# First layer's head norms in two sets, with most of the scale spreads between the input products

**Profile.** The page is one execution under the profiler, slowest core; times in us unless marked ns, Lnnn a source line. Parts: engine busy times, 40 slices in busy tenths (PEclk is TensorE's granted clock), DMA queues, the critical chain, the costliest instruction groups (busy, mean ns, idle before and its releaser), DMA issues.

```text
span 2437.8 us, 37784 instructions
## 1 busy us (share of the span) xinstructions
PE 2364.8 (97%) x14538; PEld 2238.3 (92%) x14538; DVE 1152.4 (47%) x2144; ACT 674.6 (28%) x1247; POOL 596.1 (24%) x413
## 2 busy tenths in 40 slices
PE   5999999999999999999999998899999999999999
PEld 5898755899999999999999997699999999999999
DVE  7213377245454455554455133415555445445554
ACT  6211277242211112222225222514222221112221
POOL 3111033342212122222224121333222221212221
PEclk9998799999999999999999998899999999999999
DMA  5213000111111111111111112011111111111112
GB/s 202 86 44 139 5 1 1 29 44 61 44 43 35 42 47 48 52 52 52 43 35 51 44 44 95 4 43 35 52 53 52 52 43 43 35 42 44 50 52 84
DMA packets 36288, 123.29 MB, mean 51 GB/s; under 512 B 5264, under 2 KB 9968, under 8 KB 34896
## 3 DMA queue, kind: packets, MB, share of 16 engines
q1 hardware_dynamic: 26208, 95.43, 12.7%
q10 hardware_dynamic: 10000, 26.76, 2.9%
HBM read 115.57 MB, written 8.63 MB: 51 GB/s over the span
## 4 chain that ended last, share of the span: by engine, by line
PE 87%; DVE 5%; issue 4%; ACT 2%; POOL 1%; ACTq 0%; DMA 0%; DVEq 0%; POOLq 0%
PE ps L449 26%; PE ps L450 26%; PE ps L451 25%; PE ps L645 2%; DVE h_lo L1258 2%; PE ps L672 2%; PE ps L578 1%; PE ps L659 1%; PE ps L610 1%; ACT s_exp L1014 1%; DVE z L1645 1%; PE ps L722 1%; PE ps L560 1%; ACT p_t L850 0%; DVE s_exp L1424 0%
## 5 line engine op out<-in xcount | busy, mean ns | idle before, releaser
L449 PE MATMUL ps<-h_hi,w_hi 128*128 128x352 f32 x3120 | 1012.7, 325 | 14.9 <-DVE h_lo L1258 5.6
L450 PE MATMUL ps<-h_lo,w_hi 128*128 128x352 f32 x3120 | 1001.5, 321 | 0.0
L451 PE MATMUL ps<-h_hi,w_lo 128*128 128x352 f32 x3120 | 1000.7, 321 | 0.0
L356 POOL TENSOR_TENSOR w_lo<-raw,w_hi 128x1024 fp32r<-128x1024 f32 x138 | 345.1, 2502 | 1497.3 <-ACT w_hi L850 1497.3
L449 PEld LDWEIGHTS ps<-h_hi,w_hi 128*128 128x128 f32 x3120 | 586.3, 188 | 36.5 <-issue 22.3
L450 PEld LDWEIGHTS ps<-h_lo,w_hi 128*128 128x128 f32 x3120 | 587.2, 188 | 0.0
L451 PEld LDWEIGHTS ps<-h_hi,w_lo 128*128 128x128 f32 x3120 | 585.9, 188 | 0.0
L1565 DVE TENSOR_TENSOR x<-x,ps 128x352 f32<-128x352 f32 x528 | 270.7, 519 | 173.9 <-PE ps L451 173.1
L449 PE MATMUL ps<-g_hi,d_hi 128*128 128x352 f32 x1056 | 340.4, 322 | 3.5 <-DVE g_lo L1558 3.5
L450 PE MATMUL ps<-g_lo,d_hi 128*128 128x352 f32 x1056 | 339.9, 322 | 0.0
L451 PE MATMUL ps<-g_hi,d_lo 128*128 128x352 f32 x1056 | 339.7, 322 | 0.0
(11 more groups left out here) (175 smaller groups left out, 1897.0 us busy)
## 6 DMA issues: line engine op xcount, KB each, us to landing
raw<-in_w SPq DMA_DIRECT2D x182, 512.0 KB, 3.6
x<-in_x_t ACTq DMA_DIRECT2D x4, 1056.0 KB, 10.0
out_y<-x ACTq DMA_DIRECT2D x8, 528.0 KB
s_mk<-in_s_mk ACTq DMA_DIRECT2D x2, 2048.0 KB, 9.5
s_mv<-in_s_mv ACTq DMA_DIRECT2D x2, 2048.0 KB, 14.6
mem_x<-in_mem_t ACTq DMA_DIRECT2D x1, 1024.0 KB, 7.0
s_k<-in_s_k ACTq DMA_DIRECT2D x2, 512.0 KB, 4.4
s_v<-in_s_v ACTq DMA_DIRECT2D x1, 1024.0 KB, 17.1
```

The source lines that it names most:

```text
L356: pool.tensor_tensor(lo, raw[:, slot], hi.bitcast(F32), ALU.subtract).then_inc(prepped, 1)
L449: pe.matmul(out, a, hi_x(k), start=(first and n == 0), stop=False)
L450: pe.matmul(out, a, lo_x(k), start=False, stop=False)
L451: ins = pe.matmul(out, b, hi_x(k), start=False, stop=(last and n == len(ks) - 1))
```

**Starting point.**

| | before |
|---|---|
| time, median of 3 | 2444.57 us (2442.19 to 2445.79) |
| span of the profiled execution | 2437.8 us |
| TensorE busy | 2364.8 us (97%) |
| VectorE busy | 1152.4 us (47%) |
| ScalarE busy | 674.6 us (28%) |
| GpSimd busy | 596.1 us (24%) |
| mean granted clock of TensorE | 0.980 |

**Reference program.**

```python
h = rms_norm(x, p['norm1_g'][i])
z = h @ p['w_in_a'][a]
q, k, v, xq = jnp.split(z, [A_Q, A_Q + A_KV, A_Q + 2 * A_KV], axis=-1)
q = rms_norm(q.reshape(n, t, A_HEADS, HEAD_DIM), p['q_norm_a'][a])
k = rms_norm(k.reshape(n, t, A_KV_HEADS, HEAD_DIM), p['k_norm_a'][a])
v = v.reshape(n, t, A_KV_HEADS, HEAD_DIM)
...
xq = rms_norm(xq.reshape(n, t, X_HEADS, HEAD_DIM), p['xq_norm'][i])
xo = memory_attention(xq, mk, mv)
```

**Patch.** The statistics run one unit behind instead of two. They come in two sets, tiles 0 to 5 and tiles 6 to 9, each with its own root and reciprocal. Spreads 0 to 17 (tiles 0 to 5) stand in units 8 to 10: for each chunk one in the middle of its products and one behind them, all through bank 7. The second set's reciprocal is made in unit 11. Spread 18 stands in the middle of the last chunk of unit 11, and 19 and 20 behind it. Spreads 21 to 29 follow after the last unit, with the five steps of the transposes of v between them. The diff:

```diff
--- before.py
+++ after.py
@@ -88,7 +88,22 @@
 
 def spreads_a():
 
-    return [(q // NCH, q % NCH, 1 + q % 5, q - 4 if q >= 5 else None) for q in range(30)]
+    out = [(q // NCH, q % NCH, 7, q if q else None) for q in range(18)]
+    banks = [1, 2, 3, 4, 5]
+    for q in range(18, 30):
+        p = q - 18
+        out.append((q // NCH, q % NCH, 7 if p == 0 else banks[(p - 1) % 5], 18 if p == 0 else q - 4 if p >= 6 else None))
+    return out
+
+
+def spreads_at(u, c):
+
+    if 8 <= u < 11:
+        q = 6 * (u - 8) + 2 * c
+        return [q], [q + 1]
+    if u == 11 and c == 2:
+        return [18], [19, 20]
+    return [], []
 
 
 def spread_b(q):
@@ -451,7 +466,7 @@
                     ins = pe.matmul(out, b, hi_x(k), start=False, stop=(last and n == len(ks) - 1))
                 return ins
 
-            def unit(n, r, slot, w=None, early=None, after=None):
+            def unit(n, r, slot, w=None, early=None, after=None, mid=None):
 
 
 
@@ -465,6 +480,8 @@
                     t0 = c * CH
                     landed = None if w is None else \
                         (lambda k: pe.wait_ge(h_ready, KD * NCH * w + piece_index(w, c, k) + 1))
+                    if mid is not None:
+                        landed = lambda k: mid(c) if k == KD // 2 else None
                     products(ps[:, 3 * slot + c, 0:CH],
                              lambda k: w_hi[:, slot, k * P:(k + 1) * P], lambda k: w_lo[:, slot, k * P:(k + 1) * P],
                              lambda k: h_hi[:, k, t0:t0 + CH], lambda k: h_lo[:, k, t0:t0 + CH],
@@ -555,12 +572,39 @@
 
                 idx = tiles.index(t)
                 pe.wait_ge(m["z_sq"], idx + 1)
+                if l == 0 and idx == 6:
+
+                    pe.wait_ge(m["z_root"], 1)
                 zs = z_sq if l == 0 else z_sq1
                 for c in range(NCH):
                     mm = pe.matmul(ps[32 * c:32 * c + 32, 6, 0:CH], sel[:, sel_of(l, t), :],
-                                   zs[:, idx % 2, c * CH:(c + 1) * CH], start=(idx == 0),
-                                   stop=(idx == len(tiles) - 1), skip_group_check=True)
+                                   zs[:, idx % 2, c * CH:(c + 1) * CH], start=(idx == 0 or l == 0 and idx == 6),
+                                   stop=(idx == len(tiles) - 1 or l == 0 and idx == 5), skip_group_check=True)
                 mm.then_inc(m["z_stat"], 1)
+
+            def spread_a(q):
+                s_i, c, bank, need = spreads_a()[q]
+                pe.wait_ge(mx[0]["z_rstd"], 1 if q < 18 else 2)
+                if need is not None:
+                    pe.wait_ge(mx[0]["z_normed"], need)
+                pe.matmul(ps[:, bank, 0:CH], sel_t[32 * c:32 * c + 32, s_i, :], rstd[32 * c:32 * c + 32, :],
+                          start=True, stop=True).then_inc(mx[0]["z_spread"], 1)
+
+            def turn_v(q):
+                m = mx[0]
+                if q == 0:
+                    pe.wait_ge(freed[0], 3 * ((R_INA + IN_A) // 2))
+                    pe.wait_ge(freed[1], 3 * ((R_INA + IN_A) // 2))
+                    pe.wait_ge(m["z_normed"], 19)
+                if q >= 2:
+                    pe.wait_ge(m["turned_taken"], q - 1)
+                bank = 7 if q % 2 == 0 else 0
+                for b in ([2 * q, 2 * q + 1] if q < 4 else [8]):
+                    w, t0 = (BLOCK, TS + b * BLOCK) if b < 8 else (TS, 0)
+                    for t in range(2):
+                        at = ((b % 2) * 2 + t) * P
+                        mm = pe.transpose(ps[0:w, bank, at:at + P], z[:, 10 + t, t0:t0 + w], ident[:, :])
+                mm.then_inc(m["turned"], 1)
 
             def sample_attention(l):
                 m = mx[l]
@@ -742,34 +786,30 @@
                             pe.wait_ge(m["z_normed"], need)
                         pe.matmul(ps[:, bank, 0:CH], sel_t[32 * c:32 * c + 32, s_i, :], rstd[32 * c:32 * c + 32, :],
                                   start=True, stop=True).then_inc(m["z_spread"], 1)
-                    unit(s0 + u, (r0 + u) // 2, u % 2, after=after if l == 1 and u >= IN_B - 3 else None)
-                    if u - 2 < len(tiles):
-                        mixer_stats(l, tiles, m, tiles[u - 2])
+                    def mid_a(c):
+                        for q in spreads_at(u, c)[0]:
+                            spread_a(q)
+
+                    def after_a(c):
+                        for q in spreads_at(u, c)[1]:
+                            spread_a(q)
                     if l == 0:
+                        unit(s0 + u, (r0 + u) // 2, u % 2, after=after_a, mid=mid_a)
+                        for t in ([0, 1] if u == 2 else [u - 1] if u - 1 < len(tiles) else []):
+                            mixer_stats(l, tiles, m, t)
                         memory_step(u)
+                    else:
+                        unit(s0 + u, (r0 + u) // 2, u % 2, after=after if u >= IN_B - 3 else None)
+                        if u - 2 < len(tiles):
+                            mixer_stats(l, tiles, m, tiles[u - 2])
                 if l == 0:
 
-                    for q in range(5):
-                        if q == 0:
-                            pe.wait_ge(freed[0], 3 * ((R_INA + IN_A) // 2))
+                    for q in range(21, 30):
+                        if q == 23:
                             pe.wait_ge(freed[1], 3 * ((R_INA + IN_A) // 2))
-                        if q >= 2:
-                            pe.wait_ge(m["turned_taken"], q - 1)
-                        bank = 7 if q % 2 == 0 else 0
-                        for b in ([2 * q, 2 * q + 1] if q < 4 else [8]):
-                            w, t0 = (BLOCK, TS + b * BLOCK) if b < 8 else (TS, 0)
-                            for t in range(2):
-                                at = ((b % 2) * 2 + t) * P
-                                mm = pe.transpose(ps[0:w, bank, at:at + P], z[:, 10 + t, t0:t0 + w], ident[:, :])
-                        mm.then_inc(m["turned"], 1)
-                if l == 0:
-
-                    pe.wait_ge(m["z_rstd"], 1)
-                    for s_i, c, bank, need in spreads_a():
-                        if need is not None:
-                            pe.wait_ge(m["z_normed"], need)
-                        pe.matmul(ps[:, bank, 0:CH], sel_t[32 * c:32 * c + 32, s_i, :], rstd[32 * c:32 * c + 32, :],
-                                  start=True, stop=True).then_inc(m["z_spread"], 1)
+                        spread_a(q)
+                        if q % 2 == 1:
+                            turn_v((q - 21) // 2)
                 else:
                     pe.wait_ge(freed[0], 3 * ((R_INB + IN_B) // 2))
                     pe.wait_ge(freed[1], 3 * ((R_INB + IN_B) // 2))
@@ -1146,9 +1186,11 @@
                         act.activation(zs[:, u % 2, :], z[:, t, :], ACT.Square).then_inc(m["z_sq"], 1)
                     if l == 0:
                         memory_step(u)
-                    if u == len(tiles) + 1:
-
-                        act.wait_ge(m["z_stat"], len(tiles))
+                    if l == 0 and u in (6, 10) or l == 1 and u == len(tiles) + 1:
+
+                        act.wait_ge(m["z_stat"], len(tiles) if u != 6 else 6)
+                        if l == 0 and u == 10:
+                            act.wait_ge(m["z_rstd"], 1)
                         act.activation(root[:, :], ps[0:96, 6, 0:CH], ACT.Sqrt, bias=cols[0:96, 0:1],
                                        scale=cols[0:96, 1 + l:2 + l]).then_inc(m["z_root"], 1)
 
@@ -1601,6 +1643,14 @@
                     for e in range(KD, KD * NCH):
                         low_of_h(2, e)
 
+            def normalise_a(q):
+                t, c, bank, _ = spreads_a()[q]
+                g_c = qgain[:, 0:1] if t < 6 else hgain[:, 1:2] if t < 8 else qgain[:, 1:2]
+                dve.wait_ge(mx[0]["z_spread"], q + 1)
+                zz = z[:, t, c * CH:(c + 1) * CH]
+                STT(out=zz, in0=zz, scalar=g_c, in1=ps[:, bank, 0:CH], op0=ALU.mult, op1=ALU.mult) \
+                    .then_inc(mx[0]["z_normed"], 1)
+
             for l in range(2):
                 m = mx[l]
                 tiles = stat_tiles(l)
@@ -1612,12 +1662,24 @@
                         dve.wait_ge(mem_vt, 2)
                         dve.wait_ge(mem_stored, 16)
                     for c in range(NCH):
-                        dve.wait_ge(proj, 3 * (r0 + u) + c + 1)
                         if u == 0:
                             dve.wait_ge(rb_taken, NCH * 2 * l + c + 1)
                         cs = slice(c * CH, (c + 1) * CH)
+                        if l == 0:
+                            for q in spreads_at(u, c)[0]:
+                                normalise_a(q)
+                        dve.wait_ge(proj, 3 * (r0 + u) + c + 1)
                         TT(z[:, unit_tiles(l)[u], cs], ps[:, 3 * (u % 2) + c, 0:CH], rb[:, cs], ALU.mult) \
                             .then_inc(freed[u % 2], 1)
+                        if l == 0:
+                            for q in spreads_at(u, c)[1]:
```

(19 more changed lines are left out.)

**After the run.** Change in run time: +0.56%.

| | before | after |
|---|---|---|
| time, median of 5 | 2442.19 us (2439.74 to 2445.79) | 2457.21 us (2451.93 to 2462.0) |
| ratio | 1 | 1.0056, 95% interval 1.0041 to 1.0071 |
| span of the profiled execution | 2437.8 us | 2457.4 us |
| time of that execution | not given | 2459.11 us |
| TensorE busy | 2364.8 us (97%) | 2373.0 us (97%) |

The change makes the kernel slower by 15.0 us between the medians (10 to 17 us by the interval). I had forecast 5.1 us, and the measured time lies outside the range.

What follows compares the result with a forecast made beforehand. TensorE was taken to bound the stretch: products and loads end 19 x 0.36 + 0.92 = 7.8 us later, first scores 5.1 us later, so 2444.6 + 5.1 = 2449.7 us; range 2445.5 to 2453.5 us, 8 times in 10.

Steps and rivals of the forecast that it cites:

- What bounds the stretch: First layer's input products: TensorE has no gap, so anything put among them moves their end and the cache loads, 7.8 us.
- The tail hides behind the loads: After the last product: nine normalisations and the V transposes need some 10 us, hidden behind the loads' 20.7 us.
- The price of a spread among the products: Each of nineteen spreads ahead of the last product: 0.28 us itself plus 0.08 us entering and leaving, 0.36 us.
- The statistics one unit behind: One more tile of statistics ahead of the last product: its three statistics products cost 0.92 us there.
- The other side: Loads don't end the wait: tail shrinks from 22 to 8 us, gain about 6 us; faster by over 0.2%: 0.06.

**Why the prediction was too low.**

**The main cause.** Eighteen of the thirty scale spreads, and a nineteenth in unit 11, were put singly between the products of a saturated TensorE, and each cost 0.98 us there (0.78 us for the three that stand directly before statistics), 16 x 0.98 + 3 x 0.78 = 18.0 us in all. The product stretch of the first layer grew by 18.99 us (131.84 to 150.83). With all the spreads put back behind the products, and the statistics in one set again, the kernel took 2439.3 us beside 2442.1 for the kernel before and 2457.2 for the change.

**What bounds the stretch: right.** I had said that anything put among the products moves their end, and with it the five cache loads, which wait for that end. In the changed kernel's chain the load of s_v stands right before the first scores. They start 20.67 us after the last chunk was taken, where I had 20.7 us from the products' end. Letting the first scores wait for the two key loads only took the kernel from 2457.2 to 2442.3 us, with the products as long as before.

**The tail hides behind the loads: right.** I gave the shortened tail some 10 us. It took 8.7 us (last chunk taken at 236.7, the transposed k copied from 245.4), and TensorE then idled 12.05 us. Of the 12 us of VectorE work taken out of the tail only 2.5 us came back, from 23.20 us between the last chunk and the first scores to 20.67. I had 2.7 us, as the kernel before started its scores that much later than its last load landed.

**The price of a spread among the products: wrong, and this is the step that failed.** I had taken 0.28 us, a third of three consecutive spreads in the old tail (0.84 us), and added 0.08 us for leaving and re-entering. Those three belong to three chunks, whose scales lie in three different groups of 32 partitions. The changed kernel's trace has one, two and three such spreads in a row at 0.85, 0.86 and 0.87 us: they run at the same time, and dividing by three gives a price that none of them pays alone. The change issues them one at a time, through one bank. The 0.08 us is what the 0.92 us of the statistics leaves over those 0.84 us, and it was too small in its turn: the two kernels below give 0.38 us.

Two kernels that differ from each other only in the order of the spreads settle it. With six sets of three in three groups of rows a set cost 1.00 us and the kernel took 2444.4 us; with six sets of three in the same group of rows a set cost 2.17 us and the kernel took 2454.2 us. So a spread alone is about 0.60 us of its own and 0.38 us for leaving and re-entering, and a further one costs 0.60 us in the same rows but 0.01 us in other rows. The split in 0.60 and 0.38 supposes that each spread in the same rows adds the same. The Trainium skill's page "TensorEngine Tiling (Array Packing)" has both halves under "Key Properties": different tiles can load weights and multiply in parallel, and changing the tiling mode drains the engine. The traces agree with the first half by the 0.85, 0.86 and 0.87 us above. They show no drain as such, but 0.38 us for leaving and re-entering fits the second.

**The statistics one unit behind: right in kind.** I had given 0.92 us for the tenth statistics tile, which now comes ahead of the last product. With the spreads put back the product stretch was only 0.66 us longer than before. In that kernel as in the changed one the first two tiles' statistics stand back to back in one stop of 1.31 us, where one tile alone takes 0.72 us, so the added tile costs 0.59 us and no second way in and out.

**The sum with the right term.** 18.0 + 0.92 - 2.7 = 16.2 us, against 16.5 us in the traces and 15.0 us between the medians (10 to 17 by the interval). With 0.36 us for a spread the same sum had given 5.1 us. That sum was put on 2444.6 us, the median of three executions, where 26 executions later gave 2442.1: by this chance the forecast time, 2449.7 us, came out 2.4 us nearer to the measured 2457.2.

**The other side.** I had named the case that the loads don't end the wait, with a gain of 6 us. It didn't occur, and even with the first scores freed from most of the loads the kernel only came back to 2442.3 us. In its trace the time from the last chunk to the first scores is 23.20 - 12.08 = 11.1 us shorter than in the kernel before, and the products' 19 us outweigh that.

**What to carry to other kernels.**

When small products that use part of the rows are seen one behind the other in a trace, ask whether they run at the same time before dividing their stretch by their number; a run of one, two and three (0.85, 0.86, 0.87 us here) tells it at once. If they must go between the products of a busy TensorE, put them there in sets that use different row groups, each with its own bank: here three then cost as much as one. And before work is moved out of a tail, look for what else ends there: a load that can only be issued at the end of the stretch into which the work goes is moved by all of it, and hides what the tail saves.

**What was not expected of the hardware.**

The level of TensorE's clock didn't follow the changes of the code in this stretch. In the changed kernel it was 1.00 through the whole tail until 246 us and fell to 0.50 while TensorE idled for the loads. In the kernel whose first scores wait for the keys alone the same tail, instruction for instruction, ran at 0.50 from 242 us on, with two spreads of it at 1.54 us instead of 0.86. The windows view of the latter (stretch, its length, busy time of each engine, granted clock, DMA share, GB/s):

```profile
160.00:236.00 76.00, 76.00 (x403) 60.03 (x403) 22.88 (x35) 7.80 (x8) 9.61 (x4) 1.00 0.11 35
...
242.00:254.00 12.00, 10.76 (x38) 7.34 (x37) 3.25 (x10) 1.94 (x4) 0.01 (x1) 0.50 0.97 402
```

and those of the changed kernel:

```profile
244.00:246.00 2.00, 0.50 (x3) 0.11 (x2) 1.92 (x8) 0.75 (x2) 0.00 (x0) 1.00 0.90 356
...
248.00:250.00 2.00, 0.00 (x0) 0.00 (x0) 0.00 (x0) 0.00 (x0) 0.00 (x0) 0.50 1.03 428
```

TensorE had been busy without a gap up to 236 us in both. A single trace of this part can therefore be off by a few us in either direction, and a difference of 5 us has to be read from the median of several executions; the ten of that kernel lay between 2438.9 and 2450.5 us.

Within one kernel the time also goes with the mean granted clock of the whole execution: the changed kernel took 2462.0 us at 0.978 and 2451.9 at 0.983, the kernel before 2448.5 at 0.976 and 2436.7 at 0.982. That mean is itself something that the execution brings about, so the executions with 0.980 alone are only a rough check of the comparisons:

| kernel | executions at 0.980 | us |
|---|---|---|
| before (of 26) | 5 | 2438.8 to 2442.5 |
| spreads put back behind the products | 6 | 2438.8 to 2443.1 |
| sets of three in different groups of rows | 4 | 2444.2 to 2446.5 |
| sets of three in the same group of rows | 3 | 2454.2 to 2457.1 |
| first scores wait for the keys alone | 1 | 2450.5 |
| changed | 2 | 2457.2 and 2459.1 |

The order of the kernels by what their spreads cost stays as it was. What doesn't stay is the advantage of the kernel with the spreads put back over the kernel before (2439.3 and 2442.1 us by the medians). Waiting for the keys alone gains only some 8 us here instead of 14.9, by a single execution.
